# Moving steps in the fixed order of a two-network forward pass: start-up loads, bias tables, branch gates and root slack

**Profiler page.** How to read it: one execution, slowest core, us unless ns; L and a number is a source line. 1 busy time by engine, 2 the same in 40 slices (tenths; PEclk the granted TensorE clock), 3 DMA queues, 4 the chain that set the end, 5 groups by cost and what they waited for, 6 DMA issues and landing times.

```text
span 2191.2 us, 43402 instructions
## 1 busy us (share of the span) xinstructions
PE 2165.5 (99%) x17592; PEld 2085.9 (95%) x17592; DVE 1510.9 (69%) x2614; ACT 1195.5 (55%) x2053; POOL 299.8 (14%) x273
## 2 busy tenths in 40 slices
PE   9999999999999999999999999999999999999998
PEld 8899989999998999999999999999999999989998
DVE  6767676886578677779856666676656665886654
ACT  5655466665546455567655444455445444665443
POOL 1000112000101011220002210002210220231211
PEclk9999999999999999999999999999999999999999
DMA  7335435355633354455565655335555555435553
GB/s 258 117 124 144 134 112 198 117 176 174 219 116 125 107 152 136 130 174 165 184 201 194 194 188 177 130 129 182 185 187 178 193 183 186 152 120 169 187 188 127
DMA packets 97959, 356.61 MB, mean 163 GB/s; under 512 B 10992, under 2 KB 12144, under 8 KB 97632
## 3 DMA queue, kind: packets, MB, share of 16 engines
q1 hardware_dynamic: 95328, 342.47, 48.1%
q0 software_dynamic: 2000, 10.38, 1.7%
q10 hardware_dynamic: 432, 0.99, 0.1%
HBM read 352.68 MB, written 1.12 MB: 161 GB/s over the span
## 4 chain that ended last, share of the span: by engine, by line
PE 90%; DVE 6%; ACT 2%; issue 1%; DMA 1%; POOL 0%; DVEq 0%; ACTq 0%; SPq 0%
PE pd L1347 26%; PE pd L1358 25%; PE pd L1355 25%; DVE wlo L2228 2%; PE ps L1347 1%; PE pt L1491 1%; PE ps L1355 1%; PE pd L1507 1%; PE ps L1358 1%; ACT whi L1803 1%; PE ps L1466 1%; PE ps L1700 1%; PE pd L1613 1%; PE pd L1521 1%; PE ps L1479 1%
## 5 line engine op out<-in xcount | busy, mean ns | idle before, releaser
L1347 PE MATMUL pd<-xh,whi 128*128 128x256 f32 (+2 forms) x3328 | 974.0, 293 | 0.9 <-ACT xh L1829 0.4
L1803 ACT ACTIVATE whi<-raw 128x1024 fp32r<-128x1024 f32 x618 | 651.3, 1055 | 586.3 <-PE pd L1358 559.9
L2228 DVE TENSOR_TENSOR wlo<-raw,whi 128x1024 fp32r<-128x1024 f32 x618 | 768.3, 1244 | 269.2 <-ACT whi L1803 266.7
L1358 PE MATMUL pd<-xh,wlo 128*128 128x256 f32 (+2 forms) x3319 | 942.7, 284 | 0.4 <-DVE wlo L2228 0.4
L1355 PE MATMUL pd<-xl,whi 128*128 128x256 f32 (+2 forms) x3319 | 942.0, 284 | 0.0
L1347 PEld LDWEIGHTS pd<-xh,whi 128*128 128x128 f32 x3328 | 628.5, 189 | 26.3 <-issue 19.8
L1355 PEld LDWEIGHTS pd<-xl,whi 128*128 128x128 f32 x3319 | 625.4, 188 | 2.4
L1358 PEld LDWEIGHTS pd<-xh,wlo 128*128 128x128 f32 x3319 | 626.9, 189 | 0.8 <-DVE wlo L2228 0.8
L1358 PE MATMUL pd<-ah,wlo 128*128 128x256 f32 (+1 forms) x992 | 280.9, 283 | 0.0
L1355 PE MATMUL pd<-al,whi 128*128 128x256 f32 (+1 forms) x992 | 279.9, 282 | 0.0
L1347 PE MATMUL pd<-ah,whi 128*128 128x256 f32 (+1 forms) x992 | 279.5, 282 | 0.0
(11 more groups left out here) (369 smaller groups left out, 3047.7 us busy)
## 6 DMA issues: line engine op xcount, KB each, us to landing
raw<-in_w SPq DMA_DIRECT2D x648, 512.0 KB, 3.6
TA<-scr POOLq DMA_DIRECT2D x2, 1392.0 KB, 11.3
C<-in_c POOLq DMA_DIRECT2D x1, 2432.0 KB, 10.5
TD<-scr POOLq DMA_DIRECT2D x2, 1056.0 KB, 7.7
TD<-scr POOLq DMA_DIRECT2D x2, 768.0 KB, 12.7
h<-in_h SPq DMA_DIRECT2D x4, 272.0 KB, 5.5
out<-u SPq DMA_DIRECT2D x8, 128.0 KB, 1.8
C<-in_c POOLq DMA_DIRECT2D x1, 800.0 KB, 15.0
```

Of the source, the lines that this page charges most:

```text
L1347: e.matmul(out, hi, xh, start=begin, stop=False)
L1358: last = e.matmul(out, lo, xh, start=False, stop=end)
L1803: e.activation(m.whi[i][:, 0:n], m.raw[c % NRAW][:, 0:n], ACT.Copy).then_inc(*self.up("ac_hi", ("hi", c)))
L2228: e.tensor_tensor(m.wlo[i][:, 0:n], m.raw[c % NRAW][:, 0:n], m.whi[i][:, 0:n].bitcast(F32), ALU.subtract).then_inc(*self.up("dv_lo", ("lo" ...
```

**Timings so far.**

| quantity | value |
|---|---|
| time, median of 3 runs | 2192.99 us (2192.53 to 2194.05) |
| time of the profiled execution | 2192.99 us |
| span of the profiled execution | 2191.2 us |
| granted TensorE clock, mean | 0.998 |
| TensorE matmul busy | 2165.5 us, 99% |
| VectorE busy | 1510.9 us, 69% |
| ScalarE busy | 1195.5 us, 55% |
| GpSimd busy | 299.8 us, 14% |
| TensorE's share of the chain that ended last | 90% |
| read from HBM | 352.68 MB |

**Reference program.**

```python
def first_block(...):            # twice: a mixer of four branches, then a convolutional FFN
    h = rms_norm(x)
    proj = h @ w_in              # q, k, v of branches a, b, c, d; r of branch b; four gates
    a = diff_attention(...)      # needs a bias table gathered by relative position
    b = gla(...) * silu(r)       # r: 512 columns, four tiles of 128
    c, d = mla(...), window_gqa(...)
    x = x + rms_norm(sum(sigmoid(gate_n) * (branch_n @ w_branch_n)) @ w_out)
    x = x + rms_norm(conv_ffn(rms_norm(x)))

def second_block(...):           # twice
    x = x + 0.5 * swiglu_ffn(x)
    x = x + retention_dilated_mixer(x)   # first layer
    x = x + stick_breaking_mixer(x)      # second layer
    x = x + 0.5 * swiglu_ffn(x)
```

**Patch.** Six groups of steps get other times. The large load of gains is issued by ScalarE between the first two scaled inputs instead of after the eighth, and both engines wait for it earlier. The bias tables are computed at 1.2 chunks instead of 4, with the load of the constants `C1`, the bias load of branch a and the lambda dots moved up with them. The tanh of the four `r` tiles is written into the tile's own PSUM buffer instead of into a spare part of `u8`, so that buffer is released by the product after it, which comes 0.6 chunks after the tile instead of after all four tiles. `b_q` comes 3 chunks earlier. In stage 4 the first three pairs lose 0.4 to 1.2 chunks that stood between the matmuls and their products, and in the retention group norm 0.45 chunks between the square and the matmul that sums it are gone.

```diff
         for t in br:
+            self.keep("pd", t.key, t.end + 0.8)
             self.step("dv", t.end + 0.1, "silu_in", stage, t, t.key[2])
             self.step("ac", t.end + 0.25, "silu_tanh", l, t)
-            self.step("dv", br[3].end + 1.5 + 0.5 * t.key[2], "silu_mul", l, t)
+            self.step("dv", t.end + 0.6, "silu_mul", l, t)
...
         if l == 0:
-            self.bias_tables(c0 + 4.0)
-        self.step("gp", c0 + 5.6 if l == 0 else c0 + 0.1, "load_ta", l)
+            self.bias_tables(c0 + 1.2)
+        self.step("gp", c0 + 4.5 if l == 0 else c0 + 0.1, "load_ta", l)
         self.step("dv", c0 + 2.6, "a_pad", l)
-        self.step("dv", c0 + 6.7, "lam_dots", l)
-        self.step("ac", c0 + 6.8, "lam_exp", l)
-        self.step("dv", c0 + 7.2, "lam_sum", l)
+        self.step("dv", c0 + 2.7, "lam_dots", l)
+        self.step("ac", c0 + 2.8, "lam_exp", l)
+        self.step("dv", c0 + 3.2, "lam_sum", l)
...
-        self.step("dv", t + 6.7, "b_q", l)
+        self.step("dv", t + 3.7, "b_q", l)
...
     def bias_tables(self, t):
         self.step("pe", -0.01, "fill", 0)
         self.step("gp", t - 20, "load_btab")
-        self.step("gp", t + 4.0, "load_c1")
+        self.step("gp", t + 1.7, "load_c1")
...
         for j, (g, v) in enumerate(pairs):
-            s = v.end + (0.4 + 0.4 * j if v in order[:6] and stage == 4 else 0.0)
-            self.keep("pd", v.key, s + 0.4)
+            s = v.end
...
             self.step("ac", s + 1.0, "ret_sq", p)
-            s += 0.45
             self.hold("pd", s + 1.3, s + 1.6, ("ret_var", p))
             self.step("pe", s + 1.3, "ret_var", p)
...
-    p.step("ac", 0.55, "load_gains")
+    p.step("ac", -1.8, "load_gains")
     for engine in ("ac", "dv"):
-        p.step(engine, 3.5, "gains")
+        p.step(engine, 2.0, "gains")
...
-        e.activation(self.m.u8[:, 4 + t.key[2], :], self.m.BR[:, t.key[2], :], ACT.Tanh, scale=0.5).then_inc(
+        e.activation(self.buf("pd", t.key)[:, 0:T1], self.m.BR[:, t.key[2], :], ACT.Tanh, scale=0.5).then_inc(
...
-            dst, room = self.m.BR[:, j, :], [("bias_stored",)] if l == 0 else []
-            done = [("silu_in", l, j), ("free", "pd", t.key)]
+            dst, room, done = self.m.BR[:, j, :], [("bias_stored",)] if l == 0 else [], [("silu_in", l, j)]
...
-        e.scalar_tensor_tensor(R, self.m.u8[:, 4 + t.key[2], :], 1.0, R, ALU.add, ALU.mult).then_inc(
-            *self.up("dv_out", ("silu_mul", l, t.key[2])))
+        e.scalar_tensor_tensor(R, self.buf("pd", t.key)[:, 0:T1], 1.0, R, ALU.add, ALU.mult).then_inc(
+            *self.up("dv_out", ("silu_mul", l, t.key[2]), ("free", "pd", t.key)))
```

**Outcome.** New time over old: 1.0069, so slower.

The changed kernel takes 2208.95 us (median), against 2193.05 us of the kernel before: a ratio of 1.0069 with a 95% interval of 1.0056 to 1.0083, so 0.7% slower: 15.9 us by the medians, 15.1 us by the ratio. One of the four executions in that median ran with TensorE at half clock for nearly all its length (3508.93 us) and is not part of the ratio. The profiled execution took 2207.68 us, with a span of 2205.9 us and a mean granted clock of 0.996 (before: 0.998).

What follows compares the result with a forecast made beforehand. The prediction took TensorE to bound the kernel, busy 2165.5 of 2191.2 us. Its terms, 1.8 + 0.5 + 0.5 - 0.5 = 2.3 us, gave 2195.3 us, range 2191.3 to 2201.

Steps and rivals of the forecast that it cites:

- silu and `b_q` at about 0: Mixers: the moved silu product and `b_q` load engines that TensorE doesn't wait for there, so they cost about 0.
- The start: Kernel start: overlapping TensorE waits for the third chunk's low part and for the gains, together 1.8 us.
- wait for a late low part: Kernel start: a 767 KB load put ahead makes the third chunk's low part up to 1.9 us later, wait about 1.2 us.
- wait for the gains: First bias matmul, near 13 us: gains issued near 7.6 land 5.5 us later, at 13.1 us or later; overlaps the low-part wait.
- Stage 4: Stage 4: VectorE waits 1.39 us per pair for GpSimd's scaling, which may hold back low parts; 0.5 us.
- The retention norm: Hybrid stage: moving the matmul 1.3 us earlier nearly uses up about 1.5 us of slack; 0.5 us over four pairs.
- Given back: Where results come earlier through the moved silu product, `b_q` and dots: perhaps 0.5 us gained.

**Why the prediction was wrong.**

The prediction was 2195.3 us (+2.3 us), in a range of 2191.3 to 2201 us, with slower by over 0.2% at 0.27. Measured were 2208.95 us. Its frame was right: TensorE bounds the kernel, 99% busy before and 98% after, no matmul was added, and the change lets go of slack. That TensorE idles only 26 us in all bounds what can be gained, though, and not what can be lost.

**Main cause.** The moved steps stand earlier in engines that work in a fixed order. There they either hold the engine up until what they need is ready, or stand ahead of something that TensorE needs sooner. Put alone into the kernel before, the early silu products of the mixers cost 4.7 us, the early `b_q` 4.6 us, the early variance matmuls of the retention 3.8 us, the early products of stage 4 3.4 us, and the early gains and bias tables 2.1 us. The largest share is that of the two mixers, where silu products and `b_q` were put ahead of the low parts of the weights on VectorE: 5.8 of 15.1 us as what the other three leave, and 4.5 of 14.7 us in the lag of the one profile (1.7 us in the first mixer, 2.8 us in the second).

**The step that failed most: silu and `b_q` at about 0.** The prediction said that they move work of engines for which TensorE doesn't wait there. It gave no other ground. TensorE's list of waits has no low part there in the kernel before, but 1.0 us for VectorE's copy `PT` in the first mixer, and VectorE's share of 69% is one over the whole kernel. In the second mixer of the kernel before, VectorE has no idle time where they now stand. It is the third of the busy times (PE, PEld, DVE, ACT, POOL) in this window of 20 us, 19.96:

```profile
684.00:704.00 20.00, 19.13 (x151) 17.98 (x151) 19.96 (x44) 14.15 (x32) 5.88 (x2) 1.00 0.36 112
```

In the first mixer it is busy 7.96 of the 8 us from 108 us on. With only the place of the silu product changed, a single line of the plan, the kernel took 2198.33 us against 2192.68 us, and waits for low parts rose from 1.0 to 3.6 us. With `b_q` alone moved, the kernel took 2197.28 us against 2192.68 us, and VectorE needed 3.35 us for what takes 1.34 us where GpSimd is idle. In the whole change, where the low part stands ahead of it, it is 2.17 us for these two, and 1.85 and 1.87 us instead of 1.21 for the low parts. The Trainium skill, in "GPSIMD Engine Reference", section 1 (Specifications), says that GpSimd shares its SBUF interfaces with VectorE and that VectorE's instructions with two SBUF inputs contend for them; this trace agrees, with 3.35 against 1.34 us for two products that read two SBUF tensors each.

**The start: 1.8 us forecast, 2.1 us timed, and the closeness is luck.** The prediction had a wait for a late low part of 1.2 us, and a wait for the gains that overlaps it. TensorE never waited for the low part. It was done 1.3 us later (16.32 us instead of 15.06), which the wait for the gains covered. The gains were issued at 6.04 us, earlier than the 7.6 us assumed, but landed 8.9 us after it, at 14.9 us, and not the 5.5 us that an issue 7 us later had shown. Why it took longer is not shown: the DMA engines were nearly full in both places. TensorE stood 2.0 us for them (1.6 us with the start-up part alone), and the clock went to its lower level right behind, which cost up to 1.9 us more, where the prediction had nothing. The bias matmuls, 1.0 us for the larger one, only moved here from 22 to 27 us, where 1.7 us of lag came back, so that 3.0 us stayed between the two profiles.

**Stage 4: the mechanism was right, 0.5 us was too small.** With this part alone VectorE waited 3.7 us for GpSimd's scaling in three waits, in order, with the next low part behind them, and TensorE waited 1.8 us for that. The clock then fell as well. Together this took 3.4 us by the timing. The 1.39 us per pair of the forecast fits two of the waits (1.37 and 1.36 us) by accident: it is the mean time of GpSimd's scaling over the kernel, but here that takes 0.74 us, and ScalarE's silu of 0.42 us ahead of it is the other large piece.

**The retention norm: 0.5 us forecast, 3.8 us with this part alone.** The slack of 1.5 us was read from one pair, the first, and taken to hold for all four. There it was 1.43 us, but the matmul moved over 1.7 us of work and not 1.3, waited 0.32 us, and the pair lost 0.53 us. The last pair had no slack at all: its matmul waited 0.18 us already before, for a PSUM buffer released by the gate's product, and 1.59 us once it was moved. The wait of that line was in the trace before (0.2 us) and was not followed.

**Given back: 0.5 us forecast, no gain shown.** Two waits of the mixers did become shorter: that for `PT` of 1.0 us in the first is gone, and one of 0.9 us in the second is 0.3 us. Both come just behind the new waits, where TensorE is late already (in the first mixer the lag goes up to 5.8 and back to 4.6 us), so they only take off part of that cost. Whether the earlier results did it or the lateness alone, no run separates.

**The clock had no term.** In the changed kernel TensorE's clock went to its lower level for 3.4 us in four places, before in one: three more, about 5 of the 14.7 us between the profiles. The prediction put this at nothing. Two follow a wait in every trace that has the wait: the one behind the wait for the gains (2 traces) and the one in stage 4 (2 traces), and in no trace without it. The third, near 706 us, came in the changed kernel and with the silu part alone, but not in the one trace with only the product's place changed, though TensorE waited 1.9 us for low parts around there. No fall followed the wait of 1.59 us in the retention norm. And some come without any such wait: near 159 us in six of the eight traces, two of them of kernels changed only from stage 4 on, and near 747 us in two. What decides this was not settled, and how often each fall comes is known from one trace for each kernel.

**What to carry to other kernels.**

In a kernel whose engines work in a fixed order, a pause in front of a step can be room for what must overtake it. Before moving a step forward, look at the busy time of its engine in that stretch, not in the whole, and at what comes next on it for the engine that bounds the kernel; look at every repetition of the step, since the last had no slack where the first had 1.4 us. Where the bounding engine is 99% busy, a wait of 2 us cost nearly 4 in two places here, as the granted clock fell behind it.

**What the runs showed of the hardware that I had not expected.**

In the middle of these eight traces the clock is at its lower level only in stretches of 3.4 us. Some stand behind waits of TensorE as short as 1.6 to 2.0 us with dense matmuls on both sides; elsewhere a wait of 1.59 us had no such effect, and some stretches (near 757 us in the kernel before, near 159 and 747 us in changed ones) came with no long wait just ahead of them. Two products of VectorE over 128x544 elements took 1.34 us alone and 2.17 to 3.35 us beside a product of GpSimd. A silu product over 128x272 with both inputs in SBUF took 1.60 us beside it, and 0.43 us with one input in PSUM. A load of 767 KB landed 8.9 us after its issue in the changed kernel at the start, 5.5 us in the kernel before, where it was issued 7 us later.
